# The eight middle steps of the second feed-forward stage written as a hardware loop of four turns instead of straight-line code

### What is the reference?

```python
def dwconv_centred(x, w, b):
    L = x.shape[1]
    pad = CONV_W // 2
    xp = jnp.pad(x, ((0, 0), (pad, pad), (0, 0)))
    return sum(xp[:, j:j + L] * w[j] for j in range(CONV_W)) + b

def conv_gated_mlp(h, w_up, conv_w, conv_b, w_down):
    gate, up = jnp.split(h @ w_up, 2, axis=-1)
    return (jax.nn.gelu(dwconv_centred(gate, conv_w, conv_b), approximate=True) * up) @ w_down
```

### Which lines change?

Steps 2 to 9 of the second feed-forward stage become a loop of `FF2_ITERS = (11 - 3) // 2 = 4` turns with two steps in each turn, on SyncE (the DMA issues), ScalarE, VectorE and TensorE. Steps 0, 1 and 10 stay as they were. The same chunks are loaded, converted and multiplied in the same order; the semaphore targets, the DMA addresses and the columns of convolution weights now come from the loop's register.

```diff
@@ sync
             ff2_step(Place(0))
             ff2_step(Place(1))
-            for j in range(2, STEPS2 - 1):
-                ff2_step(Place(j))
+            with sp.Fori(0, FF2_ITERS) as i:
+                ff2_step(Place(2, i, 2))
+                ff2_step(Place(3, i, 2))
             down(Place(C_END - SLOTS), w_down, Place(STEPS2 - 1))
@@ scalar
-            for j in range(2, STEPS2 - 1):
-                ff2_step(Place(j))
+            with act.Fori(0, FF2_ITERS) as i:
+                ff2_step(Place(2, i, 2))
+                ff2_step(Place(3, i, 2))
@@ vector
-            for j in range(2, STEPS2 - 1):
-                ff2_step(Place(j))
+            with dve.Fori(0, FF2_ITERS) as i:
+                ff2_step(Place(2, i, 2))
+                ff2_step(Place(3, i, 2))
@@ tensor
-            for j in range(2, STEPS2 - 1):
-                ff2_step(Place(j))
+            with pe.Fori(0, FF2_ITERS) as i:
+                ff2_step(Place(2, i, 2))
+                ff2_step(Place(3, i, 2))
```

### What did one profiled run look like?

One profiled execution on the slowest core, in us unless ns is written; L12 is line 12 of the kernel. 1 busy time (PEld: TensorE's weight loads), 2 busy tenths in 40 slices (PEclk: granted clock), 3 DMA queues, 4 the chain that ended last, 5 costly groups with the idle time before them and its releaser, 6 DMA issues. The chain is left out here.

```text
span 2785.9 us, 50263 instructions
## 1 busy us (share of the span) xinstructions
PE 2726.0 (98%) x21116; PEld 2635.4 (95%) x21116; DVE 1899.7 (68%) x2409; ACT 1175.7 (42%) x1228; POOL 0.2 (0%) x4
## 2 busy tenths in 40 slices
PE   7999999998999999999999999999899999999998
PEld 7989999998999999999999899948899999999998
DVE  6777877886888787878882235746666666666666
ACT  4666554333543434343342233324444444444443
POOL 0000000000000000000000000000000000000000
PEclk9999999999999999999999999999999999999999
DMA  7666666665888777878752253323455555555552
GB/s 279 219 233 213 218 220 229 241 242 177 265 267 272 263 269 268 271 267 271 263 203 98 91 167 128 124 73 106 147 183 185 183 182 182 182 182 183 183 186 100
DMA packets 282681, 558.27 MB, mean 200 GB/s; under 512 B 10407, under 2 KB 16840, under 8 KB 282056
## 3 DMA queue, kind: packets, MB, share of 16 engines
q1 hardware_dynamic: 282104, 553.60, 58.3%
q10 hardware_dynamic: 400, 2.11, 0.3%
HBM read 553.57 MB, written 2.10 MB: 199 GB/s over the span
## 5 line engine op out<-in xcount | busy, mean ns | idle before, releaser
L880 DVE TENSOR_TENSOR WL<-RAW,WH 128x1024 fp32r<-128x1024 f32 x840 | 1019.6, 1223 | 719.3 <-ACT WH L476 705.7
L476 ACT ACTIVATE WH<-RAW 128x1024 fp32r<-128x1024 f32 x840 | 887.9, 1059 | 1433.9 <-PE PS L1588 1313.0
L1586 PE MATMUL PS<-XH,WH 128*128 128x256 f32 x4288 | 1226.2, 286 | 21.2 <-issue 9.8
L1587 PE MATMUL PS<-XL,WH 128*128 128x256 f32 x4288 | 1217.7, 284 | 0.0
L1588 PE MATMUL PS<-XH,WL 128*128 128x256 f32 x4288 | 1217.6, 284 | 0.0
L1586 PEld LDWEIGHTS PS<-XH,WH 128*128 128x128 f32 x4288 | 827.1, 193 | 24.7 <-issue 13.1
L1587 PEld LDWEIGHTS PS<-XL,WH 128*128 128x128 f32 x4288 | 827.1, 193 | 1.2 <-issue 0.7
L1588 PEld LDWEIGHTS PS<-XH,WL 128*128 128x128 f32 x4288 | 826.8, 193 | 0.0
L1586 PE MATMUL PS<-HH,WH 128*128 128x256 f32 x1728 | 489.4, 283 | 0.0
L1588 PE MATMUL PS<-HH,WL 128*128 128x256 f32 x1728 | 489.1, 283 | 0.0
L1587 PE MATMUL PS<-HL,WH 128*128 128x256 f32 x1728 | 489.1, 283 | 0.0
(11 more groups left out here) (240 smaller groups left out, 1887.1 us busy)
## 6 DMA issues: line engine op xcount, KB each, us to landing
RAW<-in_w_ff SPq DMA_DIRECT2D x128, 1024.0 KB, 5.5
RAW<-in_w_in SPq DMA_DIRECT2D x112, 1024.0 KB, 5.0
RAW<-in_w_up SPq DMA_DIRECT2D x88, 1024.0 KB, 4.9
adab<-in_ada_w SPq DMA_DIRECT2D x128, 512.0 KB, 4.5
RAW<-in_w_down SPq DMA_DIRECT2D x44, 1024.0 KB, 4.9
ada1b<-in_ada_w SPq DMA_DIRECT2D x64, 512.0 KB, 5.9
RAW<-in_w_out SPq DMA_DIRECT2D x32, 1024.0 KB, 5.0
RAW<-in_w_oa SPq DMA_DIRECT2D x8, 1024.0 KB, 5.0
```

The lines of the kernel that those rows point to most:

```text
L476: A(WH[:, c.base % 2, hs], RAW[:, c.base % SLOTS, hs], ACT.Copy).then_inc(hi_done, 1)
L880: tt(WL[:, b, hs], RAW[:, c.base % SLOTS, hs], WH[:, b, hs].bitcast(f32), ALU.subtract)\
L1586: MM(out[:, f, :], wh, xh, start=first and f % 2 == 0, stop=False, skip_group_check=True)
L1587: MM(out[:, f, :], wh, xl, start=False, stop=False, skip_group_check=True)
```

### How long did it take before?

| | |
|---|---|
| device time, median of 3 (lowest to highest) | 2789.7 us (2787.77 to 2790.0) |
| profiled execution: its own time, its span | 2787.77 us, 2785.9 us |
| instructions in the span | 50263 |
| PE (TensorE matmul) busy | 2726.0 us, 98% |
| PEld (TensorE weight load) busy | 2635.4 us, 95% |
| DVE (VectorE) busy | 1899.7 us, 68% |
| ACT (ScalarE) busy | 1175.7 us, 42% |
| DMA | 558.27 MB, mean 200 GB/s |
| DMA queue q8, kind instruction | 135 packets, 2.21 MB, 0.3% of 16 engines |

### Faster or slower?

The kernel now needs 0.95% more time.

The changed kernel took 2816.08 us (median of 4 runs, 2814.7 to 2817.86) against 2789.01 us for the kernel before (4 runs, 2787.77 to 2790.0): a ratio of 1.0095, with a 95% interval of 1.0081 to 1.0109. It is 27 us slower. The change adds only loop control on each engine, and the same chunks are loaded, converted and multiplied.

The account below looks back on a forecast made before the run. The prediction took TensorE's matmuls and weight loads to bound the second feed-forward stage. Loop control on TensorE and delays on the other engines added 0 + 0, so the time stayed at 2789.7 us, range 2787.0 to 2794.0 us.

Parts of the forecast that it names:

- TensorE sets the pace of the stage: Second feed-forward stage: TensorE is busy 400.00 of 400.00 us, and each step takes 69.12 us, 576 matmuls of 0.12 us.
- Registers, DMA issues, entry, exit, and the loops of ScalarE, VectorE and SyncE cost nothing: Second feed-forward stage: added loop control adds 0 us; delays on VectorE's or ScalarE's queue are taken up by free time.
- A jump back costs TensorE 0.0 us, because the loop of the first feed-forward stage shows it: Second stage's loop: each jump adds 0.0 us, as first-stage steps take 46.96 us inside a turn and across the jump.
- If the jump leaves its queue empty, each of four turns costs one wait for issue: TensorE's new loop: four waits of 5.5 us add 22 us, giving 2811.7 us; slower by over 0.2% had chance 0.09.

Follow-up runs that it names:

- turns of 2122: The changed kernel with 5 of the 16 lo x hi matmuls of each chunk left out in TensorE's loop; 2743.71 us, one run.
- turn of 1882: The changed kernel with 10 of the 16 lo x hi matmuls of each chunk left out in TensorE's loop; 2683.07 us, one run.

### Why was the prediction wrong?

The main cause of the 27 us is that TensorE fetches its code again after each of the three jumps back. Its new loop has 2362 instructions in one turn (a matmul counts as two, weight load and matmul) and does not stay in the engine's instruction store: the instruction queue brings 12 blocks of 16 KB again in each of the second and third turns, and one of them is under way in the first hole after each jump. With only TensorE's code of the stage written out again, and the loops of the other engines kept, the kernel took 2788.57 us, a ratio to the kernel before of 1.0004.

**TensorE sets the pace of the stage.** Right. A step within a turn takes 69.12 us before and after, 576 matmuls at 0.12 us, and every hole on TensorE goes into the end in full: three steps of 78.30, 78.51 and 78.06 us make 27.5 us.

**Registers, DMA issues, entry, exit, and the loops of ScalarE, VectorE and SyncE cost nothing.** Right. With only TensorE's code written out again the ratio is 1.0004 (0.9994 to 1.0013); and with TensorE's loop the interval across the entry is still 69.12 us, and the part behind the last step differs by 0.06 us.

**A jump back costs TensorE 0.0 us, because the loop of the first feed-forward stage shows it.** Here the prediction failed. The reading was right: there every step takes 46.96 us, across a jump or not. It was carried over as if it were a property of jumps, and it is one of a turn whose code stays. A turn has 1597 instructions there and 2362 here. With TensorE's loop of the first stage written as three turns of 3190 instructions, its own jumps cost 6.5 us each and the kernel took 2801.5 us (ratio 1.0054). With this stage's turn cut to 1594 instructions, by leaving out every lo x hi matmul, and its start moved by one step, its jumps cost 0.0 us (47.70 or 47.71 us for each step).

The trace before already held the warning. Between 900 and 1360 us, in the first stage's loop, the DMA view has no instruction queue, while the code written out around it brings in 16 KB about every 15 us. A loop that fetches nothing must already lie in a store, and nothing showed that the store would hold a turn 1.48 times as long. The Trainium skill, in "Runtime: NRT & Kernel Launch", section "Instruction fetch mechanics", states 128 KiB for TensorE, 2048 instructions, filled in 16 KiB blocks of 256; the turn of 2362 is above that, and the traces agree for the turns of 2122, 2362 and 3190 instructions, which did not stay, and for that of 1597, which did. But a turn of 1882, below 2048, did not stay either, and one of 1594 stayed at one place and not at another, so the count alone does not decide. The same section says that a taken branch stalls when its target is not in the current window of two blocks; the loop of 1597 instructions, over six blocks long, has no stall and no fetch, so for TensorE the measurement decides against that sentence.

**"If the jump leaves its queue empty, each of four turns costs one wait for issue."** The prediction named this as its strongest way to slower, with 2811.7 us, and gave slower by over 0.2% a chance of 0.09. The wait was of the right kind, but it did not say what would empty the queue beyond the longer code of a turn, and its size was close by luck, from two errors that cancel. It counted four jumps at 5.5 us, the longest wait for issue elsewhere in the trace; there are three, at 8.9 to 9.4 us. The first of them is two holes (4.1 and 2.0 us) and 3.0 us from matmuls at the half clock that follow.

**Length and place.** With all lo x hi matmuls left out, the turn of 1594 instructions costs 3.6 to 3.7 us at each jump where the new loop stood, with 9 blocks fetched in a turn, and nothing when the loop begins one step earlier. The second hole of the changed kernel comes some 16 matmuls behind the jump's target. If it marks the end of the fetched block in which the target stands, the target is about 217 instructions into a block of 256 (an estimate), and a turn of 1594 from there touches 8 blocks. From one step earlier it touches 7, as does the first stage's loop, and both of these cost nothing. Eight blocks are just the 128 KiB that the Trainium skill gives TensorE in "Runtime: NRT & Kernel Launch", section "Instruction fetch mechanics". That the eighth is lost to code fetched ahead was argued and not tested. The packet counts speak for it: the turns of 1594, 1882, 2122 and 2362 instructions, which by this estimate touch 8, 9, 10 and 11 blocks, brought 9, 10, 11 and 12, one more each; the first stage's turn of 3190, which from its own place touches 13, brought 15.

**What stays open.** The price of one jump that misses was 3.6 to 3.7 us for the turn of 1594 instructions, 3.5 to 4.3 for 1882, 4.6 to 5.4 for 2122, 8.9 to 9.4 for 2362 and 6.5 for 3190 (the turns of 1594, 1882 and 2122 were measured in one run each). The first hole ran from 2.5 to 4.4 us between matmul starts, and the half clock followed it in some jumps only. Part of this is when the fetch begins: with 2362 instructions the packet began 1.5 us or more into the first hole (last matmul start 2328.68, packet between 2330.2 and 2330.4 us), with 1594 instructions about 1 us ahead of it (packets between 2283.6 and 2283.8, last matmul start 2284.72 us). Why it begins sooner for some turns was not isolated.

### What carries over to other kernels?

The cost of a loop on the engine that sets the pace was here not that of a branch: it was that of fetching the code again when a turn did not stay in the instruction store. Before rolling or unrolling, count that engine's instructions in one turn (a matmul is two), and look whether the instruction queue falls silent during a loop that is already there; a loop known to be free says nothing about a longer one. When a turn is close to the limit, try it shorter or with another start: here the same turn of 1594 instructions cost 10.9 us in three jumps or nothing. On the engines with slack (SyncE, ScalarE, VectorE) the same loop cost nothing.

### What did the runs show of the hardware?

- TensorE kept a turn of 1597 instructions with no code fetched for 460 us. One of 1594 instructions it kept or not, depending on where the loop began: 27 blocks fetched in 280 us of loop at one place, none in 270 us one step earlier.
- At the first jump back of the new loop, after the hole of 4.1 us, the granted clock was 0.51 for the next 3 us, the 1.2 GHz level, and matmuls started every 0.21 instead of 0.12 us; it fell a second time after the hole of 2.0 us, when the engine had run about nine matmuls at the full clock again. The Trainium skill, in "TensorE: Matmul & The Clock Gate", section "Part 1: The HAM clock gate", names these two levels, and the trace agrees. The half clock added 3.0 us to 6.2 us of idle time.
- The DMA engines had time for the code: the instruction queues take 0.3% of them over the span, and from 2336 to 2338 us, in the second hole, the DMA share is 0.00. The holes are waiting time on one engine and not a lack of bandwidth.
